# Turning V of two chunks by one set of products, and placing state products between tiles of the output gate

**Profile.** How to read it: one execution, slowest core, us unless ns; L and a number is a source line. 1 busy time by engine, 2 the same in 40 slices (tenths; PEclk the granted TensorE clock), 3 DMA queues, 4 the chain that set the end, 5 groups by cost and what they waited for, 6 DMA issues and landing times.

```text
span 1420.8 us, 28523 instructions
## 1 busy us (share of the span) xinstructions
PE 1365.2 (96%) x11734; PEld 1333.7 (94%) x11734; DVE 856.9 (60%) x1312; ACT 585.1 (41%) x771; POOL 23.1 (2%) x38
## 2 busy tenths in 40 slices
PE   5999999698999998999999999999999999999997
PEld 5999999588899886999999999999999999999996
DVE  5555544678995577755555555555457866555543
ACT  6333333376543434633333353333333345333332
POOL 0000000301000000000000000000000000000000
PEclk9999999899998999999999999999999999999999
DMA  6433344332233112444434444443443444444342
GB/s 231 148 131 136 129 142 142 119 121 89 77 116 115 36 42 103 149 148 148 148 120 143 155 170 146 146 144 116 153 161 146 149 148 149 148 148 148 122 145 98
DMA packets 44221, 188.98 MB, mean 133 GB/s; under 512 B 15889, under 2 KB 17297, under 8 KB 28017
## 3 DMA queue, kind: packets, MB, share of 16 engines
q1 hardware_dynamic: 44144, 187.89, 38.4%
HBM read 182.65 MB, written 5.22 MB: 132 GB/s over the span
## 4 chain that ended last, share of the span: by engine, by line
PE 91%; DVE 3%; ACT 3%; issue 1%; POOL 1%; DMA 0%; ACTq 0%; DVEq 0%; SPq 0%
PE psum L346 50%; PE psum L378 22%; PE psum L829 4%; PE psum L518 4%; PE psum L874 2%; PE psum L855 1%; ACT w_hi L255 1%; DVE w_lo L260 1%; PE psum L964 1%; PE psum L1079 1%; PE psum L1054 1%; PE psum L948 1%; PE psum L1128 1%; PE psum L1148 1%; PE psum L1112 1%
## 5 line engine op out<-in xcount | busy, mean ns | idle before, releaser
L260 DVE TENSOR_TENSOR w_lo<-w_raw,w_hi 128x2048 fp32r<-128x2048 f32 (+1 forms) x186 | 384.4, 2067 | 221.8 <-ACT w_hi L255 221.5
L346 PE MATMUL psum<-x_hi,w_hi 128*128 128x322 f32 (+2 forms) x1600 | 499.2, 312 | 17.0 <-DVE w_lo L260 17.0
L255 ACT ACTIVATE w_hi<-w_raw 128x2048 fp32r<-128x2048 f32 (+1 forms) x186 | 322.1, 1732 | 443.7 <-PE psum L346 226.9
L346 PE MATMUL psum<-x_hi,w_lo 128*128 128x322 f32 (+2 forms) x1600 | 500.0, 313 | 0.0
L346 PE MATMUL psum<-x_lo,w_hi 128*128 128x322 f32 (+2 forms) x1600 | 499.6, 312 | 0.0
L346 PEld LDWEIGHTS psum<-x_hi,w_hi 128*128 128x128 f32 x1600 | 303.5, 190 | 18.7 <-DVE w_lo L260 18.6
L346 PEld LDWEIGHTS psum<-x_hi,w_lo 128*128 128x128 f32 x1600 | 302.3, 189 | 0.0
L346 PEld LDWEIGHTS psum<-x_lo,w_hi 128*128 128x128 f32 x1600 | 301.3, 188 | 0.2
L378 PE MATMUL psum<-h_hi,w_lo 128*128 128x322 f32 (+2 forms) x704 | 219.8, 312 | 0.0
L378 PE MATMUL psum<-h_lo,w_hi 128*128 128x322 f32 (+2 forms) x704 | 219.2, 311 | 0.0
L378 PE MATMUL psum<-h_hi,w_hi 128*128 128x322 f32 (+2 forms) x704 | 218.8, 311 | 0.0
(11 more groups left out here) (233 smaller groups left out, 1419.4 us busy)
## 6 DMA issues: line engine op xcount, KB each, us to landing
w_raw<-in_gu SPq DMA_DIRECT2D x88, 1024.0 KB, 4.7
w_raw<-in_down SPq DMA_DIRECT2D x64, 704.0 KB, 4.0
w_raw<-in_mix SPq DMA_DIRECT2D x16, 1024.0 KB, 4.8
w_raw<-in_scin SPq DMA_DIRECT2D x12, 1024.0 KB, 4.8
w_raw<-in_wo SPq DMA_DIRECT2D x4, 1024.0 KB, 4.7
w_raw<-in_scout SPq DMA_DIRECT2D x4, 1024.0 KB, 4.8
s<-in_wkv SPq DMA_DIRECT2D x8, 256.0 KB, 4.3
out_wkvs<-s SPq DMA_DIRECT2D x8, 256.0 KB, 2.0
```

Of the source, the lines that this page charges most:

```text
L255: act.activation(whi[par][:, :tiles * P], raw[par][:, :tiles * P], ACT.Copy).then_inc(hi_ready, 1)
L260: dve.tensor_tensor(wlo[par][:, :n], raw[par][:, :n], whi[par][:, :n].bitcast(F32), ALU.subtract).then_inc(lo_ready, 1)
L346: last = pe.matmul(PS[:, banks[j], :n], w[:, (2 * k + j) * P:(2 * k + j + 1) * P], v[:, k, :n], start=(k == 0 and i == 0), stop=(k == KT - ...
```

**Old kernel.**

| what | value |
|---|---|
| median of 3 executions | 1423.5 us (1420.99 to 1423.55) |
| the profiled execution, its own time | 1422.6 us |
| span of its profile | 1420.8 us |
| PE busy | 1365.2 us, 96% of the span |
| DVE busy, ACT busy | 856.9 us, 585.1 us |
| first gate group to first chunk | 435.4 to 457.5 us |
| loop over chunks | 457.5 to 537 us |
| state products (L1128) in it | 10.14 us, 256 matmuls in the trace, without a gap |
| idle of PE after the first gate group | 0.94 us, at 437.27 us |
| one set of turns of V (L1054) | 1.08 us |
| mean granted clock of PE over the span | 0.986 of full speed |

**Task.**

```python
def step(S, inp):
    r_t, d_t, k_t, v_t, kk_t, b_t = inp
    S = (S * d_t[..., None, :]
         + jnp.einsum('bhij,bhj->bhi', S, -kk_t)[..., None] * b_t[..., None, :]
         + v_t[..., :, None] * k_t[..., None, :])
    return S, jnp.einsum('bhij,bhj->bhi', S, r_t)

S_fin, ys = lax.scan(step, wkv0.astype(f32), (tm(r_h), tm(d_h), tm(k_h), tm(v_h), tm(kk), tm(b_h)))
...
g = jax.nn.sigmoid(xg @ g1) @ g2
o = ((yn + bonus.reshape(bsz, t_len, D_MODEL)) * g.astype(f32)).astype(h.dtype)
return o @ w_o, S_fin.astype(wkv0.dtype), h[:, -1].astype(shift0.dtype)
```

**Modification.**

- Turns of V: a set used to give one chunk; now it gives two (its 64 columns of V are two whole chunks), except for chunk 0. There are six sets in place of eleven: two ahead of the loop and four in it, at its steps 0, 3, 5 and 7. ACT copies the second chunk of a pair in one piece and the first in two pieces of 32 partitions. A fourth buffer for turned V is added, in space of the weights.
- State products: four halves, one after each of the gate's groups, and the turns at other places between them.
- The gate's groups use two pairs of banks (0, 2, 0, 2 in place of 4, 0, 2, 4).
- The states of the first four sequences are loaded earlier in SP's order, ahead of the last weights of the mixer.

```diff
-        uv = [at(f"uv{i}", [P, PAIRS, HD], start=q + (0, 2048, 16384)[i]) for i in range(3)]
+        uv = [at(f"uv{i}", [P, PAIRS, HD], start=(q, q + 2048, q + 16384, raw_start + 12 * BIG * P)[i]) for i in range(4)]
-        BANKS.update({GATE_GROUP + i: b for i, b in enumerate((4, 0, 2, 4))})
+        BANKS.update({GATE_GROUP + i: b for i, b in enumerate((0, 2, 0, 2))})
...
             load_mix(14)
+            sp.wait_ge(rk_sum, PAIRS)
+            sp.wait_ge(lora_lo, 4)
+            sp.wait_ge(xlo_ready, 8 * XV + KT)
+            load_states(0)
             load_mix(15)
...
+        TURNS = [(9, 10), (0,), (1, 2), (3, 4), (5, 6), (7, 8)]
+        TURN_OF = {c: n for n, cs in enumerate(TURNS) for c in cs}
+        TURN_AT = {0: 2, 3: 3, 5: 4, 7: 5}
...
-                elif V_GROUP < g < GATE_GROUP:
+                elif g > V_GROUP:
                     pe.wait_ge(mix_evac, g - 1)
-                elif g == GATE_GROUP:
-                    pe.wait_ge(z_ready, 2 * PAIRS)
-                elif g > GATE_GROUP:
-                    pe.wait_ge(mix_evac, g - 2)
...
-                            last = pe.matmul(PS[rows, 6, p * HD:p * HD + HD], vy[rows, p, (c - 1) * C:(c + 1) * C], eye,
+                            last = pe.matmul(PS[rows, 6, p * HD:p * HD + HD], vy[rows, p, c * C:(c + 2) * C], eye,
                                              start=True, stop=True)
...
             gate_group(0)
+            state_rows(0, range(0, 4))
+            gate_group(2)
+            state_rows(0, range(4, 8))
+            gate_group(4)
             turn_v(0)
-            gate_group(2)
-            gate_group(4)
+            state_rows(1, range(0, 4))
+            gate_group(6)
+            state_rows(1, range(4, 8))
             turn_v(1)
-            gate_group(6)
             pe.wait_ge(v_turned, 1)
-            pe.wait_ge(mix_evac, GATE_GROUP + 2)
+            pe.wait_ge(mix_evac, GATE_GROUP + 3)
             for p in range(PAIRS):
                 for hh in range(2):
                     couple_v(0, p, hh)
-            for s in range(SCH):
-                state_rows(s)
             for i in range(CHUNKS):
                 step_x(i, 0)
                 step_x(i, 1)
-                if i + 2 < CHUNKS:
-                    turn_v(i + 2)
+                if i in TURN_AT:
+                    turn_v(TURN_AT[i])
                 step_u(i, 0)
                 step_u(i, 1)
...
-            def take_v(i):
-                c = ORDER[i]
-                act.wait_ge(turn_done, i + 1)
+            def take_v(n):
+                act.wait_ge(turn_done, n + 1)
                 src = PS[:, 6, :].rearrange("p (a b) -> p a b", b=HD)
...
+                for c in reversed(TURNS[n]):
+                    if 4 <= c < PCHUNKS:
+                        act.wait_ge(y_done, POS[c - 4] + 1)
+                    dst = uv[c % 4] if c < PCHUNKS else uvs[c - PCHUNKS]
+                    if c == TURNS[n][-1] and c:
+                        act.activation(dst[:, :, :], src, ACT.Copy)
+                        continue
                     for hh in range(2):
                         rows = slice(HD * hh + C, HD * hh + 2 * C)
...
+                        came = rows if c == 0 else slice(HD * hh, HD * hh + C)
+                        last = act.activation(dst[rows, :, :], src[came], ACT.Copy)
+                last.then_inc(v_turned, 1)
...
             take_gate(0)
-            take_v(0)
             take_gate(1)
             take_gate(2)
+            take_v(0)
+            take_gate(3)
             take_v(1)
-            take_gate(3)
```

More of the change, by code:

```diff
@@ L712, in mix_sp, with load_states @@
             load_mix(13)
+            def load_states(s):
+                for n in range(SPC * s, SPC * s + SPC):
+                    sp.dma_start(s0s[s][:, n % SPC].rearrange("p a b -> p (a b)"), wkv_dram[n]).then_inc(s0_loaded[s], 16)
             sp.wait_ge(z_stored, 16 * HEADS)
@@ L729, in load_inverses @@
                                  tt_dram[c].rearrange("(p two) s t -> two s p t", two=2)[hh]).then_inc(tt_loaded[i % 2], 16)
-            def load_states(s):
-                for n in range(SPC * s, SPC * s + SPC):
-                    sp.dma_start(s0s[s][:, n % SPC].rearrange("p a b -> p (a b)"), wkv_dram[n]).then_inc(s0_loaded[s], 16)
             def store_state(k):
@@ L743, in mix_sp @@
             load_inverses(1)
[L744 to L747, removed]
             sp.wait_ge(lo_ready, MIXB + 18)
@@ L1038, in uv_of, with turn_v @@
                 c = ORDER[i]
-                return uv[c % 3] if c < PCHUNKS else uvs[c - PCHUNKS]
-            def turn_v(i):
-                c = ORDER[i]
-                if i:
-                    pe.wait_ge(v_turned, i)
+                return uv[c % 4] if c < PCHUNKS else uvs[c - PCHUNKS]
+            def turn_v(n):
+                c = TURNS[n][0]
+                if n:
+                    pe.wait_ge(v_turned, n)
                 else:
@@ L1086, in step_u @@
                 if i == 0:
-                    pe.wait_ge(mix_evac, GATE_GROUP + 3)
+                    pe.wait_ge(mix_evac, MIX_GROUPS)
                 else:
@@ L1092, in step_u @@
                 if i + 1 < CHUNKS:
-                    pe.wait_ge(v_turned, i + 2)
+                    pe.wait_ge(v_turned, TURN_OF[ORDER[i + 1]] + 1)
                 for p in range(4 * g, 4 * g + 4):
@@ L1115, in step_s, with state_rows @@
                 last.then_inc(s_done, 1)
-            def state_rows(s):
+            def state_rows(s, pairs):
                 pe.wait_ge(s0_loaded[s], 16 * SPC)
-                if s == 0:
-                    pe.wait_ge(mix_evac, MIX_GROUPS)
-                for p in range(PAIRS):
+                pe.wait_ge(z_ready, 2 * PAIRS)
+                for p in pairs:
                     for q in range(SPC):
@@ L1130, in state_rows @@
                                              skip_group_check=True)
-                last.then_inc(sa_done, 1)
+                if p == PAIRS - 1:
+                    last.then_inc(sa_done, 1)
             def read_out(i):
@@ L1396, in chain_act @@
         def chain_act(act, take_gate, split):
-            def take_v(i):
-                c = ORDER[i]
-                act.wait_ge(turn_done, i + 1)
+            def take_v(n):
+                act.wait_ge(turn_done, n + 1)
                 src = PS[:, 6, :].rearrange("p (a b) -> p a b", b=HD)
-                if c == 0:
+                for c in reversed(TURNS[n]):
[5 more added lines that the diff above has]
+                        continue
                     for hh in range(2):
                         rows = slice(HD * hh + C, HD * hh + 2 * C)
[L1404 to L1410, removed]
+                        came = rows if c == 0 else slice(HD * hh, HD * hh + C)
+                        last = act.activation(dst[rows, :, :], src[came], ACT.Copy)
+                last.then_inc(v_turned, 1)
             def mask(k):
@@ L1445, in chain_act @@
                     act.wait_ge(u_done, 2 * i + g + 1)
-                    dst = uv[c % 3] if c < PCHUNKS else uvs[c - PCHUNKS]
+                    dst = uv[c % 4] if c < PCHUNKS else uvs[c - PCHUNKS]
                     act.activation(dst[HD:HD + C, 4 * g:4 * g + 4, :],
@@ L1449, in chain_act @@
                         .then_inc(uv_act, 1)
-                if i + 2 < CHUNKS:
-                    take_v(i + 2)
+                if i in TURN_AT:
+                    take_v(TURN_AT[i])
                 if 1 <= i <= SEQS:
```

**Estimate beforehand.** PE was taken to set the end where the change acts. The terms 3.3 + 1.3 + 0.9 - 0.6 + 3.0 = 7.9 us gave 1415.6 us, with a range of 1411.5 to 1420 us.

**Effect.** The edit saved 0.58% of the run time.

| | before | changed |
|---|---|---|
| median | 1423.55 us (1420.99 to 1424.69, 5 executions) | 1416.22 us (1415.27 to 1416.76, 5 executions) |
| ratio | | 0.9942, 95% interval 0.993 to 0.9953 |
| span of the profile | 1420.8 us | 1414.8 us |
| PE busy | 1365.2 us | 1357.9 us |
| mean granted clock | 0.986 | 0.990 |

The kernel is 0.58% faster; 1415.6 us was forecast. First two lines from the page of the changed kernel: the granted clock of PE in tenths, by slices of a fortieth of the span, and the transfers of instructions (their number, megabytes, share of the transfer engines).

What follows compares the result with a forecast made beforehand.

Steps and rivals of the forecast that it cites:

- the products at full clock: Ahead of the loop: the clock holds, so the 256 state products take about 6.8 us in place of 10.14, giving 3.3 us.
- the first chunk: Start of the loop: the first chunk, no longer at half clock, gives about 1.3 us.
- the idle time behind the first gate group: Between first gate group and loop: the state products also fill PE's idle 0.94 us, counted as 0.9 us.
- added copies of turned V on ACT: Just ahead of the loop: ACT has more copies of turned V; about 0.6 us taken back for that.
- The removed turns: In the loop: five sets of turns go, taken at 0.6 us each, 3.0 us in all.
- the forecast's bound of 0.8 us a set: Loop: `step_x` to `step_q` took 3.23 us with turns, 2.44 us without, so a set gives 0.8 us at most.
- Its reason for 0.6 us: Loop: DVE is nearly as loaded, but waits 1.64 us for PE each step, so most of the gain passes on.

**Why the prediction was right.**

**The main cause is the clock of PE, held by cutting the state products into four pieces between the gate's dense groups.** Before, turns, couplings and 256 narrow state products ran as one stretch, and about 5 us behind the last gate group the granted clock fell from 1.00 to 0.50 (2.4 to 1.2 GHz) for about 10 us, into the first chunk. In the changed kernel it stays at 1.00 from the first gate group to the end of the loop. With the products put back into one block and nothing else undone, the clock fell again, the block took 9.8 us and the kernel 1421.58 us in place of 1416.22. With all products in one block between the second and the third gate group it fell too, and the gate group behind it took 3.66 us in place of 2.05: 1422.61 us. Dense work next to the block does not do it; the separate pieces do. The mean clock of the single executions fits: 0.988 to 0.992 in the 12 with the pieces apart, 0.983 to 0.988 in the 34 with one block. What in the state products brings the clock down is open. It is not the lack of dense matmuls alone: the loop, but for one wide matmul of 0.34 us in most steps, has none, and in the kernel before the clock rose inside it, at 462.0 us. Fewer than four pieces were not tried.

**The size of that part was right.** The forecast put 3.3 us on the products at full clock, 1.3 us on the first chunk and 0.9 us on the idle time behind the first gate group: 5.5 us. With the new placement alone, and the turns of before, the stage ahead of the loop fell from 22.2 to 18.9 us and the first chunk from 6.5 to 4.4 us: 5.4 us, and the kernel took 1417.36 us, beside 1424.02 us of the kernel before. That the sum fits so well is luck, since two of its terms were off in opposite directions. The four pieces take 7.7 us, so the products gave 2.4 us and not 3.3: they ran at about 31 ns each in pieces of 64, not at the 26.6 ns of the block at full clock. The first chunk gained 2.1 us, not 1.3: in the kernel before it ran at half clock for 4.5 us (457.5 to 462.0 us), of which the forecast counted 2.6. The idle time went as forecast.

**The head of the loop cost more than forecast.** The forecast took 0.6 us for added copies of turned V on ACT just ahead of the loop; what was lost is 1.2 us, and not all of it is ACT's. The V of chunk 0 is now turned ahead of the loop, and ACT copies it in two pieces of 0.59 us each before it copies what the first chunk reads, so that PE stands still for 0.7 us. The kernel before had these two copies too, but inside the first chunk (from 462.8 us on). With the turns of before and the new placement the stage from the first gate group to the loop takes 18.9 us, in the changed kernel 19.7: 0.8 us. The other 0.4 us lie in the first chunk (4.4 to 4.8 us) and are work of PE, which is busy in it for 4.3 us in place of 3.9: the set of turns for a pair stands there, where the smaller set for chunk 0 stood.

**The removed turns gave less than forecast.** A set of turns is 32 small matmuls that bring the tokens of V onto partitions. Five sets out of nine were taken from the loop, at 0.6 us each: 3.0 us. Steps 1 to 10 of the loop (a step is one chunk, counted from 0) went from 73.2 to 70.8 us, so 2.4 us. It is not an even 0.6 us a set: steps 1, 2 and 8 gained 0.8, 1.3 and 1.1 us, and steps 3 to 7 together nothing (39.4 and 40.0 us). So the forecast's bound of 0.8 us a set, read from one step with turns and one without, does not hold. Its reason for 0.6 us was that DVE is nearly as loaded as PE but waits 1.64 us in each step, so that most of the gain could be passed on. DVE is not what limits these steps: it was busy for 5.4 to 5.8 us of steps 3 to 8, which took 7.6 to 8.3 us in the kernel before, and with about 0.45 us of DVE work taken out of each of steps 2 to 9 of the changed kernel, the loop took 75.6 us, and 75.5 us without that. What the forecast left out are pauses in PE's own stream, with no releaser in the profile: 0.4 to 0.7 us each and 2.5 us in sum in steps 3 to 6.

The traces of all seven kernels show where such pauses come from. In steps 2 to 9 of the loop they have 30 gaps of over 0.4 us between the starts of two matmuls, and all 30 stand, counted from the start of the execution, within 3 matmuls of places that lie 125.2 matmuls apart. With 32 more matmuls ahead of the loop the places kept their count, so the pause in step 6 fell 31 matmuls earlier in the step, and steps 3 to 5, now free of pauses, took 0.7 to 1.1 us less. The profile lists transfers of 16 KB of instructions (0.92 MB in 56), in the loop about one for every 125 matmuls. At none of these places in the loop (15 in each of the seven traces) does PE go on earlier than 2.1 us after the last such transfer began; at the 30 with a gap it arrived 1.0 to 2.3 us after that moment and went on 2.2 to 3.1 us after it. The Trainium skill, page "Runtime: NRT & Kernel Launch", section "Instruction fetch mechanics", states that code is refilled in blocks of 16 KiB or 256 instructions, and that the crossing is mostly hidden. The distance agrees with one such block, since 125 matmuls, each with a load of its weights, are 250 instructions; the pauses say that here the crossing was not always hidden. By this PE waits there for its code; no run changed the transfers alone. Which places bring a pause differs from kernel to kernel: in the five with merged turns, steps 1 to 10 took 69.4 to 71.8 us, so the 2.4 us hold only to about 1 us.

In sum, 5.4 - 1.2 + 2.4 = 6.6 us by the stages (6.7 us from unrounded numbers) stand against a forecast of 7.9 us; the medians moved by 7.3 us and the spans of the two profiles by 6.0 us. The forecast is right in its main mechanism, the clock. That 1415.6 us lies so near to the measured 1416.2 us is in part luck: its terms for the products, the head of the loop and the turns were too good, the one for the first chunk was too small, and the medians moved by 0.6 us more than the stages explain. By the traces the turns with their copies are worth 1.4 us on top of the placement, where the forecast had 2.4 us (3.0 - 0.6).

**What to carry to other kernels.**

Read the granted clock by stretches of a few microseconds, not by the mean over the span: a mean of 0.986 hid 10 us at half clock, and placing the narrow work in pieces between dense groups was worth 5.4 of the 6.7 us that the stages explain. When a small block is taken off an engine, look at what it hid and at what the new order puts in front of the next stage: the new order at the head of the loop took back 1.2 us. Steps that are the same in the program can differ by half a microsecond or more by where their instructions fall; compare sums over many steps, and count matmuls from the start of the execution to see whether pauses belong to places in the code.

**What the runs showed of the hardware that was not expected.**

- PE was busy in every microsecond of the block of products (2.10 of 2.10 us, 2.00 of 2.00 us) and its clock still fell to 1.2 GHz, in three kernels: before, with the block ahead of the loop, and with the block between gate groups. In the four others, where the pieces stood apart, it did not.
- PE pauses of up to 1.2 us stand at fixed places, 125.2 matmuls apart counted from the start of the execution, the same in all seven kernels; transfers of 16 KB of instructions come at the same rate. Whether a place brings a pause varies: with 32 more matmuls ahead of the loop there was none in steps 3 to 5, and pauses of 1.19 and 0.72 us in steps 6 and 7.
